# The third round's addition before a triangular solve, made by TensorE in PSUM

### Which function is being tuned?

```python
def step(S, inp):
    w_t, k_t, v_t, r_t, kk_t, akk_t = inp
    S = (S * w_t[..., None, :]
         - jnp.einsum('zbhvk,zbhk->zbhv', S, kk_t)[..., None] * akk_t[..., None, :]
         + v_t[..., :, None] * k_t[..., None, :])
    return S, jnp.einsum('zbhvk,zbhk->zbhv', S, r_t)
```

### What was edited?

For duos 0 to 9 (the first two pairs of heads) the third round has no addition on VectorE. ScalarE copies the round's product Z W from PSUM into W; the solve then runs INV over RH and over that copy, both into the same PSUM sum, since INV (RH + Z W) = INV RH + INV Z W. Duos 10 to 19 are as before.

```diff
+SUMMED_BY_SOLVE = 2 * NDUO
@@ scalar
+                if stage == 3 and d < SUMMED_BY_SOLVE:
+                    act.wait_ge(self.p_w[u], 3 * k + stage)
+                    act.activation(self.W[:, u, 0:n], PS[:, bank(d), 0:n], ACT.Copy).then_inc(self.d_w[u], 1)
@@ vector
-                if 1 <= stage <= 3:
+                if 1 <= stage <= (2 if d < SUMMED_BY_SOLVE else 3):
@@ tensor, solve
-                        last = pe.matmul(head(PS[q, bank(d)], d, c, h), INV[q, p % 2, 1, 2 * pos + h], head(self.W[q, u], d, c, h), start=True, stop=True)
+                        o, inverse, summed = head(PS[q, bank(d)], d, c, h), INV[q, p % 2, 1, 2 * pos + h], d < SUMMED_BY_SOLVE
+                        if summed:
+                            pe.matmul(o, inverse, head(RH[q, ringed(p, pos)], d, 0, h), start=True, stop=False)
+                        last = pe.matmul(o, inverse, head(self.W[q, u], d, c, h), start=not summed, stop=True)
```

### What did one profiled run look like?

The page is one execution under the profiler, slowest core; times in us unless marked ns, Lnnn a source line. Parts: engine busy times, 40 slices in busy tenths (PEclk is TensorE's granted clock), DMA queues, the critical chain, the costliest instruction groups (busy, mean ns, idle before and its releaser), DMA issues.

```text
span 562.8 us, 10565 instructions; the slowest of 8 cores (555.0 to 562.8 us)
## 1 busy us (share of the span) xinstructions
PE 477.4 (85%) x4314; PEld 384.0 (68%) x4314; DVE 348.2 (62%) x580; ACT 218.1 (39%) x472; POOL 217.5 (39%) x299
## 2 busy tenths in 40 slices
PE   0479999999999983689868998779898899999982
PEld 0236789999999963356547786667787777668861
DVE  3578355664838259667556588788889644274543
ACT  4444473323343125367303553355643312222211
POOL 0030147444454011000389405994498488600000
PEclk9989999999999988799667998799999999999997
DMA  8999413534242270611102421011102403003000
GB/s 246 288 297 279 169 39 82 184 112 164 81 118 95 90 214 1 168 44 42 29 0 75 104 66 29 1 30 30 30 1 74 153 3 114 2 2 100 16 1 38
DMA packets 23969, 50.80 MB, mean 90 GB/s; under 512 B 2032, under 2 KB 13808, under 8 KB 23920
## 3 DMA queue, kind: packets, MB, share of 16 engines
q1 hardware_dynamic: 23920, 50.12, 29.3%
HBM read 44.34 MB, written 5.77 MB: 89 GB/s over the span
## 4 chain that ended last, share of the span: by engine, by line
PE 32%; DVE 15%; POOL 7%; issue 3%; ACT 2%; DVEq 0%; POOLq 0%; ACTq 0%
PE PS L1651 6%; POOL XS L1183 3%; POOL TMP L1181 3%; PE PS L1249 3%; PE PS L1395 3%; PE PS L1660 2%; PE PS L1916 2%; DVE INV L1197 2%; DVE MX L1312 2%; PE PS L1638 2%; PE PS L1122 2%; PE PS L1374 1%; DVE INV L1318 1%; PE PS L930 1%; PE PS L1075 1%
## 5 line engine op out<-in xcount | busy, mean ns | idle before, releaser
L719 PE MATMUL PS<-HH,SPLIT 128*128 128x390 f32 x528 | 104.3, 327 | 1.1 <-DVE X L602 1.1
L719 PEld LDWEIGHTS PS<-HH,SPLIT 128*128 128x128 f32 x528 | 85.5, 189 | 6.2 <-issue 5.9
L1183 POOL TENSOR_TENSOR XS<-XS,TMP 128x31 f32<-128x31 f32 (+15 forms) x124 | 73.3, 591 | 9.7
L1181 POOL TENSOR_TENSOR TMP<-NT,XS 128x31 f32<-128x31 f32 (+15 forms) x124 | 69.2, 558 | 9.7
L300 POOL TENSOR_TENSOR SPLIT<-WR,SPLIT 128x1024 fp32r<-128x1024 f32 x11 | 26.9, 2448 | 104.2 <-ACT SPLIT L356 104.2
L1577 DVE TENSOR_TENSOR PLACE<-PS,RH 128x512 f32<-128x512 f32 (+1 forms) x60 | 37.0, 631 | 41.3 <-PE PS L1651 41.3
L719 PE MATMUL PS<-HL,SPLIT 128*128 128x390 f32 (+1 forms) x264 | 56.4, 322 | 0.5 <-DVE HL L574 0.5
L598 DVE SCALAR_TENSOR_TENSOR X<-PS,PRM,X 128x128 f32<-128x128 f32 x72 | 19.4, 343 | 44.8 <-ACT X L394 44.8
L1651 PE MATMUL PS<-PLACE 128*128 128x128 f32 x288 | 43.5, 293 | 2.0 <-DVE PLACE L1577 2.0
L609 DVE RECIPROCAL X<-X 128x1024 f32<-128x1024 f32 (+1 forms) x6 | 36.1, 6012 | 12.5 <-ACT X L404 12.4
L719 PEld LDWEIGHTS PS<-HL,SPLIT 128*128 128x128 f32 x264 | 42.9, 189 | 0.8 <-DVE HL L574 0.8
(11 more groups left out here) (269 smaller groups left out, 1020.0 us busy)
## 6 DMA issues: line engine op xcount, KB each, us to landing
WR<-in_w_slots SPq DMA_DIRECT2D x19, 512.0 KB, 5.0
LEFT<-in_w_ada SPq DMA_DIRECT2D x24, 256.0 KB, 10.1
keys<-X SPq DMA_DIRECT2D x8, 576.0 KB, 4.7
KR<-keys SPq DMA_DIRECT2D x12, 384.0 KB, 3.8
X<-in_xt SPq DMA_DIRECT2D x8, 520.0 KB, 9.4
RSTD<-in_w_ada SPq DMA_DIRECT2D x4, 512.0 KB, 4.0
LEFT<-in_w_ada SPq DMA_DIRECT2D x4, 512.0 KB, 4.7
SA<-in_w_slots SPq DMA_DIRECT2D x8, 256.0 KB, 4.2
```

The costliest lines, as they stand in the source:

```text
L719: m = pe.matmul(PS[:, slot_banks(n) + b, 0:hi - lo], w[:, n % 2, k, :], h[:, k, lo:hi], start=(k == 0 and term == 0), stop=(k == KD - 1 an ...
L1181: link(pool.tensor_tensor(t, NT[:, j + 1:32, j].unsqueeze(2).broadcast_to((P, low, left)), XS[:, j, 0:left].unsqueeze(1).broadcast_to((P, ...
L1183: step = pool.tensor_tensor(XS[:, j + 1:32, 0:left], XS[:, j + 1:32, 0:left], t, ALU.add)
```

### What were the times without the change?

| | |
|---|---|
| time, median of 2 runs | 561.66 us (561.03 to 562.3) |
| profiled execution | 564.56 us |
| its span, slowest core (core 0) | 562.8 us |
| spans of the eight cores | 555.0 to 562.8 us |
| granted clock by core | 0.942 to 0.969 |
| PE busy (matmul) | 477.4 us, 85% |
| DVE busy | 348.2 us, 62% |
| ACT busy | 218.1 us, 39% |
| POOL busy | 217.5 us, 39% |

### What was predicted before the run?

The prediction took the kernel as bound in turn by VectorE, GpSimd and TensorE where the change acts; its terms, -1.4 + 0.7 - 0.6 + 1.65, gave about +0.4 us, so 562.0 us, between 558.5 and 566.0.

### What happened to the run time?

The kernel now needs 1.2% more time.

The changed kernel takes 570.43 us (median of 11 runs, 567.31 at best) against 563.56 us for the kernel before (median of 10): a ratio of 1.0121, with a 95% interval of 1.0089 to 1.0153. It is 6.9 us slower. (The medians count all executions, the ratios leave disturbed ones out.)

What follows compares the result with a forecast made beforehand.

Steps and rivals of the forecast that it cites:

- Within 2%: Whole kernel: the outcome class of practically no change in time, given chance 0.96.
- The size of the added matmuls: TensorE, second set of solve matmuls: 9.9 us in all, 1.08 for a full duo and 0.57 for a single chunk.
- Up to 400 us: VectorE loses three additions: two save 2 x 0.7 = 1.4 us, the third's gain is eaten by duo 0's doubled matmuls.
- From 400 to 443 us GpSimd sets the pace: No gain there; TensorE gets 4.9 us more against 4.0 us idle from 410 to 450 us, so 0.7 us lost.
- Two solves from 450 us on: Solves of duos 8 and 9, in the nearly pure TensorE chain: 0.57 + 1.08 = 1.65 us lost.
- The copy "off the chain": ScalarE, only half busy, takes a copy of about 0.56 us instead of the addition, off the chain of waits.
- the prediction's sentence for the slower side: All 9.9 us of matmuls enter the chain, about 571 us; copy waiting behind exponents adds; slower by over 2%: chance 0.03.
- Ten additions gone: VectorE loses ten of sixty additions, about 0.7 us per duo: 1.4 us saved up to 400 us, 0.6 at 445 us.

### Why was the prediction wrong?

The prediction was 562.0 us, from 558.5 to 566.0, practically no change; measured were 570.43 us against 563.56. "Within 2%" held, but the time lies outside the range, on the slower side.

**The main cause.** The change gives TensorE the work of a second solve for ten duos, and TensorE has less idle time in the recurrence's ticks than this work needs in the places where it comes. The solve takes 2.02 us instead of 1.08 for a full duo and 1.11 instead of 0.64 for a single chunk, 0.94 x 8 + 0.47 x 2 = 8.5 us in all. The loss is read in the profiles from duo 1's first block product to the start of duo 10's solve, 108.6 us before and 115.4 with the change (median of the eight cores). With the second set of matmuls alone added to the kernel before, and every addition left on VectorE, the kernel took 567.77 us against 562.43 (ratio 1.0108), and duo 10's solve came 5.1 us later, of 6.8 with the whole change. On the cores whose clock did not fall at duo 1's solve it was 4.0 of 7.0 us. So some 4.5 of the 8.5 us fell into idle time; TensorE's idle time in this stretch went from 10.1 to 5.3 us there.

**The second cause.** ScalarE's copy was put behind the exponents of a later step, which wait for VectorE. In the tick after which duo 5 is solved, TensorE stood idle for 3.08 us on core 1. With the copy moved ahead of the exponents and all else as in the change, that wait is 0.83 us, the clock does not fall there, and duo 10's solve comes 3.4 us earlier. Without the doubled matmuls the same move is worth only 1.2 us, since TensorE could catch up: between duo 5's solve and duo 8's it was idle for 4.0 us before, for 0.7 us with the copy behind the exponents and the matmuls over RH left out, and not at all with the whole change. The two causes therefore don't add up as single prices.

Step by step:

- *The size of the added matmuls* (9.9 us, as 576 records cost 19.8) was about right: 8.5 us.
- *"Up to 400 us" a gain of 1.4 us, with the doubled solve of duo 0 cancelling a gain of its own.* This step failed first: up to duo 3's solve the change lost 1.15 us (on the cores whose clock did not fall at duo 1's solve), 2.5 us off the forecast. With the matmuls alone that solve comes 1.1 us later, counted from duo 0's (38.0 us before, 39.1 then; in the median of all cores 2.1 us, as the clock fell on five of them), and with the copy ahead of the exponents and the matmuls over RH left out that stretch takes 38.1 us, so the additions taken off VectorE gave nothing in it. I had taken each piece of VectorE in the chain as time that a shorter VectorE gives back. The page said otherwise: the additions waited 41.3 us for TensorE's rounds, 29 times. Duo 0's addition at 365.92 us, which stood in the chain behind VectorE's key work, was a real gain, but one of at most half a microsecond (duo 0's solve starts 5.8 us after duo 1's first block product before, and 5.3 to 5.5 us with the copy).
- *"From 400 to 443 us GpSimd sets the pace", so 4.9 us more TensorE work mostly hides and 0.7 us comes through.* Wrong in two ways. GpSimd's substitution starts when VectorE has transposed for it, in order behind additions that wait for TensorE, so a delay before 400 us moves the whole chain: with the matmuls alone it starts 1.1 us later after duo 0's solve (2.1 in the median of all cores). And from duo 3's solve to duo 8's 1.4 us came through, twice the forecast: 4.2 us of solves were added there against 4.2 us of idle time, of which 1.4 us stayed idle, as it did not lie where the added work could use it.
- *Two solves from 450 us on, 1.65 us lost.* From duo 8's solve to duo 10's it took 16.19 us instead of 14.77 in all three kernels with the doubled matmuls: 1.42 us. Here TensorE was idle for only 0.2 us, and reading the price off the chain was right.
- *The copy "off the chain", because ScalarE is only half busy.* Wrong, and worth 3.4 us, the largest single miss. An engine's busy share says nothing of its order. The price stood in the prediction's sentence for the slower side as an afterthought ("the copy waiting behind exponents") and with no number. It could have been had from the trace of before, where on core 1 the exponents' last piece ended at about 424.8 us in that tick and the solve had begun at 422.85 us.
- *Ten additions gone, 2.0 us gained in all.* With nothing paid for them (copy ahead, no matmuls over RH), it was 0.7 to 0.9 us in the trace and nothing that the timing shows.

**The clock.** In the profile of before every core had a granted clock of 1.00 from 380 to 450 us. With the change seven of the eight fall in that stretch, at duo 5's solve. Core 1 with the change, busy time by stretch of 5 us; the third figure from the end is the mean granted clock:

```profile
420.00:425.00 5.00, 3.61 (x41) 3.21 (x40) 4.12 (x8) 2.66 (x8) 4.61 (x6) 1.00 0.01 3
425.00:430.00 5.00, 3.32 (x65) 2.84 (x65) 4.95 (x6) 1.63 (x5) 4.53 (x7) 0.71 0.00 0
430.00:435.00 5.00, 5.00 (x84) 4.45 (x84) 2.31 (x6) 1.19 (x2) 4.45 (x8) 0.95 0.76 256
```

TensorE had waited 3.08 us for the copy, up to 426.68 us, and then its solve groups took 0.43 us instead of 0.23, the level of 1.2 GHz and not of 2.4. Duo 5's solve lasted 2.98 us in the median instead of 2.02, so the dip costs about 1 us there, and more in the round behind it (1.38 instead of 1.09 us on core 1). From duo 5's solve to duo 6's it took 12.2 us on the one core that kept its clock and 13.8 us on the other seven, so about 1.6 of the 3.4 us that the copy's place costs is the clock. The Trainium skill, in "TensorE: Matmul & The Clock Gate", section "What's actually happening", calls half rate the idle engine's state, which activity lifts; this trace agrees, with 0.43 against 0.23 us. The runs bear out that the dip follows the wait: with the copy moved ahead of the exponents no core shows one from 390 to 450 us, with the copy behind them and the matmuls over RH left out six cores show it in the stretch from 415 to 430 us. Such a wait does not bring it each time: ahead of duo 1's solve TensorE waits 2.5 to 2.9 us on every core of all six profiles, and the clock falls on 18 of these 48 cores. The kernel with the second set of matmuls alone has five of them and the kernel before three. What decides is not shown, nor whether the added matmuls make this dip more frequent, as the change itself has two.

### What carries over to other kernels?

Work moved between engines is paid at the price of the engine that gets it: before giving TensorE a second set of matmuls, look at who waits for whom, not at whose line stands in the chain once. Where the additions on VectorE waited 41 us in all for TensorE, taking ten of sixty away gave under 1 us. More TensorE work cost its full 1.4 us where TensorE had 0.2 us of idle time, and a third of its 4.2 us where it had as much idle time as was added. And an instruction put into an in-order engine inherits the waits of everything ahead of it: place the copy that releases the critical engine ahead of work that can be late.

### What did the runs show of the hardware?

A full duo's solve is 16 matmuls on 32x32 blocks, in the trace 32 records of 0.27 us each, and takes 1.08 us: eight times less than the records' sum. Part of that is overlap that whole-array matmuls have too, as eight of their records of 0.29 us take 1.06 us. But 32 records of the blocks take no longer than these eight, with 128 columns moving in each, so blocks on different quarters of the array run side by side. The second set, in which each matmul follows another on the same quarter, adds 0.94 us, nearly as much again, and the same whether the second adds to the first's sum (the change) or overwrites it (the second set alone): two sets paired on one quarter neither saved much nor cost extra. The Trainium skill, in "TensorEngine Tiling (Array Packing)", section "Key Properties", says that different tiles can work in parallel; 32 block records in the time of eight whole-array ones agree.

A gap of 2.6 to 3.1 us in TensorE's work was followed by half the clock on seven of eight cores, though it had run at 1.00 from 380 us on. One core, with a wait of 2.6 us, kept its clock, and two others with the same wait did not. Over all six kernels, waits of 2.5 to 3.1 us ahead of the solves of duos 1 and 5 were followed by half the clock in 31 of 64 cases; waits of 0.8 to 1.0 us ahead of duo 5's solve in none of 16.
